# Three opening weight panels instead of two, a longer warm-up and a split last sum in an eight-core hybrid decoder layer

### Which function is being tuned?

```python
def rms_norm(x, g):
    xf = x.astype(jnp.float32)
    y = xf * lax.rsqrt(jnp.mean(xf * xf, axis=-1, keepdims=True) + EPS)
    return (y * g.astype(jnp.float32)).astype(x.dtype)

def swiglu(x, w_gate, w_up, w_down):
    return (jax.nn.silu(x @ w_gate) * (x @ w_up)) @ w_down

x = x + 0.5 * swiglu(rms_norm(x, ffn1_norm), ffn1_w_gate, ffn1_w_up, ffn1_w_down)
...
return rms_norm(x, final_norm)
```

### What was edited?

`WARM` goes from 14 to 24 and `OPEN` from 2 to 3. Panel 2 thus joins the opening: its two halves are loaded behind those of panels 0 and 1, split in halves, and multiplied beside them. The first sum keeps its place in `STEPS`, now directly behind the opening (its special case behind panel 2's window goes away). The last sum waits for the squares half by half instead of for both.

```diff
-WARM = 14
-OPEN = 2
+WARM = 24
+OPEN = 3
@@ SyncE
                 for p in range(OPEN):
-                    if c == 0:
+                    if c == 0 and p < 2:
                         sp.dma_start(xT[:, p], x[:, p]).then_inc(x_loaded[p], 16)
@@ ScalarE
-                    act.wait_ge(x_loaded[p if c == 0 else c + 1], 16)
-                    A(aH[:, k], xT[:, k], ACT.Copy, scale=gains[:, 0, k:k + 1]).then_inc(ahi_done, 1)
+                    if p < 2:
+                        act.wait_ge(x_loaded[p if c == 0 else c + 1], 16)
+                        A(aH[:, k], xT[:, k], ACT.Copy, scale=gains[:, 0, k:k + 1]).then_inc(ahi_done, 1)
@@ VectorE
-                    dve.wait_ge(ahi_done, k + 1)
-                    STT(aL[:, k], xT[:, k], gains[:, 0, k:k + 1], aH[:, k].bitcast(F32), ALU.mult, ALU.subtract)\
-                        .then_inc(alo_done, 1)
+                    if p < 2:
+                        dve.wait_ge(ahi_done, k + 1)
+                        STT(aL[:, k], xT[:, k], gains[:, 0, k:k + 1], aH[:, k].bitcast(F32), ALU.mult, ALU.subtract)\
+                            .then_inc(alo_done, 1)
@@ TensorE
                     window(step, lambda b: aH[:, b], lambda b: aL[:, b], KD)
-                    if k == 2:
-
-                        pe.wait_ge(const_made, 2)
-                        pe.wait_ge(sqacc_done, KD)
-                        mm(out_of(("sum", 0))[:], ones[:], sqacc[:], start=True, stop=True).then_inc(aux_done, 1)
-                elif step == ("sum", 0):
-                    continue
                 elif kind == "sum" and k < 3:
+                    pe.wait_ge(const_made, 2)
                     pe.wait_ge(sqacc_done, KD * (k + 1))
                     mm(out[:], ones[:], sqacc[:], start=True, stop=True).then_inc(aux_done, 1)
                 elif kind == "sum":
 
-                    pe.wait_ge(sq3_done, 2)
                     for b in range(KD):
+                        if b % 4 == 0:
+                            pe.wait_ge(sq3_done, b // 4 + 1)
                         ins = mm(out[:, 0:OWN], ones[:], squares[:, b, 0], start=b == 0, stop=b == KD - 1)
```

### Where does the old version spend its time?

The page is one execution under the profiler, slowest core; times in us unless marked ns, Lnnn a source line. Parts: engine busy times, 40 slices in busy tenths (PEclk is TensorE's granted clock), DMA queues, the critical chain, the costliest instruction groups (busy, mean ns, idle before and its releaser), DMA issues.

```text
span 795.4 us, 9605 instructions; the slowest of 8 cores (791.3 to 795.4 us)
## 1 busy us (share of the span) xinstructions
PE 782.5 (98%) x3588; PEld 614.4 (77%) x3588; DVE 482.8 (61%) x629; ACT 397.9 (50%) x529; POOL 119.1 (15%) x135
## 2 busy tenths in 40 slices
PE   7999999999999999999999999999999999999997
PEld 5788888888888888888887777787788786667875
DVE  4654334333433333333498898998877787778984
ACT  5533222323232132232445655678687677579974
POOL 3132221222122100000250021020031014000000
PEclk8999999999999999999999999999999999999999
DMA  7433233222322323222353356644524589999992
GB/s 221 129 106 133 80 106 105 80 87 99 106 77 95 101 73 106 90 96 88 132 197 119 109 185 203 218 136 136 181 94 168 210 282 313 344 320 346 315 345 83
DMA packets 36238, 127.54 MB, mean 160 GB/s; under 512 B 4240, under 2 KB 4560, under 8 KB 36192
## 3 DMA queue, kind: packets, MB, share of 16 engines
q1 hardware_dynamic: 35856, 126.80, 47.7%
q0 software_dynamic: 192, 0.11, 0.3%
q10 hardware_dynamic: 144, 0.02, 0.0%
HBM read 126.64 MB, written 0.26 MB: 160 GB/s over the span
## 4 chain that ended last, share of the span: by engine, by line
PE 88%; DVE 5%; DMA 4%; ACT 1%; issue 1%; SPq 0%; DVEq 0%; ACTq 0%
PE bank L1406 21%; PE bank L1407 21%; PE bank L1408 21%; PE bank L1452 4%; DMA raw<-w 4%; PE bank L1449 4%; PE bank L1453 4%; DVE wL L1020 4%; PE bank L1551 2%; PE bank L1593 1%; PE bank L1625 1%; PE bank L1613 1%; PE bank L1618 1%; PE bank L1575 1%; PE bank L1570 1%
## 5 line engine op out<-in xcount | busy, mean ns | idle before, releaser
L1020 DVE TENSOR_TENSOR wL<-raw,wH 128x1024 fp32r<-128x1024 f32 (+2 forms) x212 | 262.1, 1261 | 186.9 <-ACT wH L752 185.9
L752 ACT ACTIVATE wH<-raw 128x1024 fp32r<-128x1024 f32 (+2 forms) x213 | 215.3, 1038 | 74.9 <-PE bank L1408 61.5
L1406 PE MATMUL bank<-aH,wH 128*128 128x512 f32 (+1 forms) x552 | 218.1, 395 | 0.2 <-DVE wL L1020 0.2
L1407 PE MATMUL bank<-aL,wH 128*128 128x512 f32 (+1 forms) x552 | 214.8, 389 | 0.0
L1408 PE MATMUL bank<-aH,wL 128*128 128x512 f32 (+1 forms) x552 | 214.8, 389 | 0.0
L1406 PEld LDWEIGHTS bank<-aH,wH 128*128 128x128 f32 x552 | 104.1, 189 | 26.7 <-issue 3.6
L1407 PEld LDWEIGHTS bank<-aL,wH 128*128 128x128 f32 x552 | 104.1, 189 | 24.6 <-issue 1.4
L1408 PEld LDWEIGHTS bank<-aH,wL 128*128 128x128 f32 x552 | 104.1, 189 | 23.8
L1407 PE MATMUL bank<-hL,wH 128*128 128x512 f32 x176 | 69.8, 396 | 0.0
L1406 PE MATMUL bank<-hH,wH 128*128 128x512 f32 x176 | 69.8, 396 | 0.0
L1408 PE MATMUL bank<-hH,wL 128*128 128x512 f32 x176 | 69.8, 396 | 0.0
(11 more groups left out here) (278 smaller groups left out, 955.6 us busy)
## 6 DMA issues: line engine op xcount, KB each, us to landing
raw<-w SPq DMA_DIRECT2D x219, 512.0 KB, 5.4
raw<-w SPq DMA_DIRECT2D x16, 448.0 KB, 3.1
xT<-xT_in SPq DMA_DIRECT2D x3, 512.0 KB, 10.0
raw<-w SPq DMA_DIRECT2D x4, 256.0 KB, 9.4
raw<-w SPq DMA_DIRECT2D x2, 444.0 KB, 3.0
xT<-xT_in SPq DMA_DIRECT2D x2, 256.0 KB, 5.7
raw<-w SPq DMA_DIRECT2D x1, 296.0 KB, 2.6
outT<-xsk SPq DMA_DIRECT2D x2, 128.0 KB, 1.8
```

What stands on the lines that cost most here:

```text
L752: A(wH[SPLIT_OF[p]][:, 0:WIDTH[p]], raw[SLOT_OF[p]][:, 0:WIDTH[p]], ACT.Copy).then_inc(hi_done, 1)
L1020: V.tensor_tensor(wL[SPLIT_OF[p]][:, 0:WIDTH[p]], raw[SLOT_OF[p]][:, 0:WIDTH[p]], wH[SPLIT_OF[p]][:, 0:WIDTH[p]].bitcast(F32), ALU.subtrac ...
L1406: mm(out, h, rh(b), start=first and b == 0, stop=False)
L1407: mm(out, h, rl_(b), start=False, stop=False)
```

### How fast was the old version?

| | us |
|---|---|
| median of 3 runs | 804.75 (803.01 to 806.57) |
| the profiled execution | 797.14 |
| its span, slowest core (core 7) | 795.4 |
| TensorE busy | 782.5 (98%) |
| VectorE busy | 482.8 (61%) |
| ScalarE busy | 397.9 (50%) |
| POOL busy | 119.1 (15%) |

### What did the forecast say?

The first sum's start, delayed by TensorE's waits and half clock, bounds the kernel. Slowest core 1: 795.3 - 1.65 + 0.4 - 1.0 = 793.05, 2.3 us below 795.4; median 804.75 - 2.3 = 802.4 us, range 799.3 to 806.3.

### Faster or slower?

Run time stayed within half a per cent, down by 0.36%.

The changed kernel takes 800.95 us where the kernel before took 803.74 us (medians of 19 runs each). The ratio is 0.9964, with a 95% interval of 0.9955 to 0.9973, that is 2.9 us less (2.2 to 3.6). 2.3 us had been forecast. The size and the sign are right; the traces show that several steps of the way there are not. Some executions of both kernels, one of the changed kernel's 19, fell into a slower state of the chip, with a lower granted clock on one or both halves of it, and the ratios here leave them out.

The account below looks back on a forecast made before the run.

Parts of the forecast that it names:

- Whatever is won ahead of 30 us is kept: After the opening: gains stay, as the second sum follows the first by 361.7 and 361.6 us.
- The sum by cores: Whole span: core 7 ends at 792.1 us, core 1 at 793.05, core 2 at 790.7; core 1 is slowest.
- Most cores, I think, keep 2.4 GHz: TensorE in the opening: filled waits hold the full clock on most cores, giving back 2.3 us on core 7.
- rival 1: Opening: the clock falls all the same, only 1.0 us at the end is won, 803.8 us; chance 0.22.
- That 1.7 us of wait: TensorE in the opening: gaps of about 1.7 and 1.2 us are left after the change.
- Core 2's 0.5 us, "with x 1 us later": Core 2's opening: stream starts at 14.9 us with 54 products left, ends at 27.5, 0.5 us won.
- Panel 3's low half, 0.4 us on core 1 and 0 elsewhere: VectorE behind the running sum and constants: the wait costs core 1 0.4 us, core 7 0; 2.4 kept for the range.
- Rival 2: Behind the first sum: VectorE's wait for constants takes the place of the clock, slower, 806.5 us; chance 0.10.
- Ten warm-up products cost nothing on the path: Start of opening: up to 3.4 us more warm-up, ending at 9.3; first block ends at 10.0, before data at 10.78.
- Squares and running sum covered: ScalarE and VectorE before the first sum: running sum ends at 26.5 us, sum due at 28.25, covered by 1.7 us.
- The last sum, 0.99 us: End of the layer: four of eight products move beside the second square, 0.99 us won on every core.
- 1.3 us for the front and 1.0 for the end: Division of the 2.3 us total: core 1's opening 1.65 less 0.4 for constants, and 1.0 at the last sum.

Follow-up runs that it names:

- late_const: Changed kernel with VectorE's wait for the constants moved from in front of panel 3's low half to the first step of down1; ratio 0.9967 against the kernel before.
- fill8: Changed kernel plus eight unused products of ones between panel 0's first and second block; ratio 0.9976 against the kernel before.
- after_again: Changed kernel unedited, on the same chip as its separately timed parts; ratio 0.9973, 2.2 us less than the kernel before.
- before_late_const: Kernel before with only VectorE's wait for the constants moved to the first step of down1; ratio 1.0005, +0.4 us.
- the parts: Kernel before with 24 warm-up products: 1.0 us less; changed kernel without long warm-up and split last sum: 0.2 less; kernel before with split last sum: 1.4 less.
- fill8_late_const: Changed kernel with eight products of ones between panel 0's first blocks and the constants' wait moved to down1; ratio 0.9968, 2.6 us less than before.
- after_third: Changed kernel unedited, once more beside variants on one chip; ratio 0.9983, 1.4 us less than the kernel before.

### Why the forecast came out right, and where its steps missed

The total of 2.3 us against 2.9 (2.2 to 3.6), and 2.2 and 1.4 in two repetitions, is right. Step by step:

- **Whatever is won ahead of 30 us is kept**: held up to the second sum, which follows the first window of a core at the same distance; core 0 has 387.97 - 27.07 = 360.9 us after, and core 7 had 392.22 - 31.02 = 361.2 before. From there to the end it was not kept in this trace: core 0 had its second sum 3.2 us earlier than in the trace before (387.97 against 391.18) and a shorter tail, and ended at 793.2 against 793.3 us. The later parts were not the same, and their clock was lower (last section).
- **The sum by cores**: the forecast took core 7, 1 and 2 each with its own x, and core 1 as the slowest. But core 2 went from early to late, and core 6 ended last. The three times of that sum did not come about; only their difference from before did.
- **"Most cores, I think, keep 2.4 GHz"**: missed in part. Three of eight fell (two and three in the repetitions), and the latest first sum did not move, 30.76 against 30.56 us. This is rival 1, to which I gave 0.22, on those cores. In the three traces of the changed kernel and the one of late_const, all ten cores whose clock fell had taken up x block 1 at 9.2 us or later, and none of the 16 that had it earlier fell. fill8 shows the cause: with products in the wait for x block 1, no core fell, nor in the three other kernels with products there. That 1.7 us of wait is the one I had seen, and left.
- **Core 2's 0.5 us, "with x 1 us later"**: the term of an early core was too small. The last x blocks were taken up at 16.9 to 19.5 us against 16.3 to 17.7 before, on average 0.9 us and not 1.9 later, and on core 0 blocks 2 and 3 at 11.37 us, earlier than the 12.19 of before. And a third panel's six products fill the time up to x blocks 2 and 3 wholly: the opening runs without a gap from 9.2 to 26.2 us on core 0, 72 products at 0.234 us. I had counted these products as done but had let the stream start again at 14.9 us, the size of this term that was wrong. Cores 0, 3 and 5 have their first sum at 25.8 to 26.2 us, 1.5 to 1.8 ahead of the earliest one before (27.63).
- **Panel 3's low half, 0.4 us on core 1 and 0 elsewhere**: missed in size and place. It costs up to 2.2 us (core 5 of after_again: window 2.63 behind the sum against 0.46), and mostly on the early cores, since a sum that comes at 26.3 us meets constants that land at 26 to 29. Rival 2's mechanism was there, but mostly on cores that were ahead, so that its outcome, slower than before, was not. late_const removed it and before_late_const showed that it was new.
- **Ten warm-up products cost nothing on the path**: held on the late cores; alone they gave 1.0 us (0.3 to 1.8). But core 0's first low half was there at 8.49 us, while its first block started at 9.21, behind the warm-up, with no later gap to take up the difference: up to 0.7 us of its sum, there hidden by the constants. The row of VectorE:

```profile
7.80 0.69 DVE L1154 TENSOR_TENSOR wL<-raw,wH 128x512 fp32r<-128x512 f32 x1 [1.77 <-ACT wH L839]
```

- **Squares and running sum covered**: held. No trace shows TensorE waiting for the running sum in front of the first sum.
- **The last sum, 0.99 us**: 0.98 in the trace, 1.4 (0.6 to 2.1) in time.

The forecast was 1.3 us for the front and 1.0 for the end, and by the times of the parts, 1.0 and 0.2 and 1.4 us, that division is near. The way there is not: the latest core won nothing at the front, the early cores won more than forecast, and the constants took part of it back. That these misses came to about the forecast sum is luck in part.

On the issue of constants the Trainium skill (DMA: Bandwidth & Descriptors, Issuing engines are not separate DMA queues) says that transfers of POOL and SyncE interleave on the same engines. The traces agree: 5.2 to 8.4 us from issue to landing for the last 16 KB after the change, beside 4.7 to 7.3 before.

What stays open: the late parts scatter more between cores and chips (401 to 410 us from the second sum to the end) than the front does. This may be why a front with all windows within 0.8 us (fill8_late_const) is not faster than one that spreads over 3.2 us (late_const). What makes this scatter was not tried; outside the changed kernel's first trace it is not the clock, which stayed at 1.00 from 390 to 770 us on every core. Nor was it tried to bring x block 1 ahead of panel 0's first half, so that no core waits for it; why ScalarE gets it at 7.5 us on some cores and only at 10.4 on others, and not always on the same ones, is open.

### What carries over to other kernels?

When a change takes work out from between two waits, list what that work covered on every engine: here the third panel's window had hidden a wait for small constants on VectorE, and moving that wait back, to a step still ahead of their use, took 0.7 us on average out of the time from the first sum to the window. When time is the slowest of eight cores, read the changed stage on all cores; an average gain of 0.5 us hid cores that were 0.4 to 1.0 us ahead of the earliest one of before (27.1 to 27.7 against 28.09) beside a latest one that was not better at all. A wait for data costs more than its length if TensorE comes out of it at half clock: cheap products inside the wait held it, products ahead of it did so only on some cores. They delay the cores that would not have waited, and here no gain in time from them was shown.

### What was not expected of the hardware?

In the changed kernel's first trace cores 6 and 7 had a granted clock of 0.81 for some 7 us in the full stream, in which products started 0.263 us apart instead of 0.234. Core 6, PE in stretches of 2 us:

```profile
22.00:24.00 2.00, 2.00 (x9) 0.81 1.06 200
...
24.00:26.00 2.00, 2.00 (x9) 0.81 0.99 257
...
30.00:32.00 2.00, 2.00 (x8) 1.00 0.12 25
```

These two cores had the lowest mean clock of the chip (0.980 to 0.988) in each of the 18 executions of the changed kernel on which the ratio rests, and one of the two ended last in every one. In the 22 executions of after_again and after_third the same kernel's cores 6 and 7 showed 0.995 to 1.000. The value lies between the clock's two levels; whether it is a mixture of them the rows do not tell, and why these two cores had it is open. It follows the place of the run and not the kernel, as far as these runs can tell.

The same trace shows a lower clock again late in the layer, on every core for part of the time between 730 and 770 us. Core 0, PE in stretches of 20 us, before and then after:

```profile
720.00:740.00 20.00, 20.00 (x91) 1.00 1.00 345
...
720.00:740.00 20.00, 20.00 (x92) 0.90 1.01 343
...
740.00:760.00 20.00, 20.00 (x86) 0.91 0.99 320
```

From the second sum to the end the cores took 404.2 us on average in this trace and 402.8 in the trace before, although the tail is 1 us shorter; in after_again it was 401.9. The change does not touch these parts. So the 2.9 us were measured on a chip whose slowest core was set in part by such stretches; the 2.2 and 1.4 us of the two repetitions were not, and the three intervals overlap.
